# Delta-rule inverses held as two 64-row diagonal blocks and multiplied on diagonal quarters of TensorE

**Profiler page.** One profiled execution on the slowest core, in us unless ns is written; L12 is line 12 of the kernel. 1 busy time (PEld: TensorE's weight loads), 2 busy tenths in 40 slices (PEclk: granted clock), 3 DMA queues, 4 the chain that ended last, 5 costly groups with the idle time before them and its releaser, 6 DMA issues.

```text
span 1101.2 us, 13725 instructions
## 1 busy us (share of the span) xinstructions
PE 999.7 (91%) x5813; PEld 743.2 (67%) x5813; DVE 511.5 (46%) x786; ACT 351.9 (32%) x450; POOL 37.6 (3%) x68
## 2 busy tenths in 40 slices
PE   9989999999899984657868999999999999999996
PEld 7988787444446531313225788498999878989995
DVE  5973574263217201101027536455555656555654
ACT  3555301663104200101023525243434343434341
POOL 1400200011000000000000000000000000000000
PEclk9989999999999997888899999999999999999999
DMA  9723410144661899999996542344545444555510
GB/s 337 216 92 139 163 68 1 76 154 153 287 249 74 356 423 421 421 421 421 421 404 252 185 159 78 103 175 181 199 182 188 155 153 154 183 199 179 202 76 39
DMA packets 67126, 229.60 MB, mean 209 GB/s; under 512 B 4080, under 2 KB 5392, under 8 KB 54272
## 3 DMA queue, kind: packets, MB, share of 16 engines
q1 hardware_dynamic: 65216, 223.51, 53.2%
q0 software_dynamic: 1632, 5.26, 1.4%
q10 hardware_dynamic: 224, 0.07, 0.0%
HBM read 227.77 MB, written 1.05 MB: 208 GB/s over the span
## 4 chain that ended last, share of the span: by engine, by line
PE 75%; DMA 12%; DVE 9%; issue 2%; SPq 2%; ACT 1%; DVEq 0%; ACTq 0%
PE bank L1212 16%; PE bank L1223 16%; PE bank L995 5%; DMA ring<-in_expert_w_up 5%; PE bank L649 4%; DMA arena<-in_expert_w_up 3%; PE bank L1121 3%; PE bank L638 3%; PE bank L888 3%; PE bank L919 3%; PE bank L1188 3%; PE bank L625 2%; DMA arena<-in_expert_w_down 2%; DVE arena L1697 2%; PE bank L1126 2%
## 5 line engine op out<-in xcount | busy, mean ns | idle before, releaser
L2120 DVE TENSOR_TENSOR w_lo<-ring,w_hi 128x2048 fp32r<-128x2048 f32 x76 | 170.7, 2288 | 97.3 <-ACT w_hi L1509 97.3
L1509 ACT ACTIVATE w_hi<-ring 128x2048 fp32r<-128x2048 f32 x76 | 141.1, 1908 | 87.9 <-PE bank L1223 86.9
L1212 PE MATMUL bank<-xT_hi,w_hi 128*128 128x256 f32 x512 | 143.9, 281 | 2.6 <-DVE xT_lo L2108 2.6
L1212 PE MATMUL bank<-xT_hi,w_lo 128*128 128x256 f32 x512 | 143.5, 280 | 0.0
L1212 PE MATMUL bank<-xT_lo,w_hi 128*128 128x256 f32 x512 | 143.2, 280 | 0.0
L1223 PE MATMUL bank<-w_hi,hidden_lo 128*128 128x512 f32 x256 | 99.9, 390 | 0.0
L1223 PE MATMUL bank<-w_lo,hidden_hi 128*128 128x512 f32 x256 | 99.8, 390 | 0.0
L1223 PE MATMUL bank<-w_hi,hidden_hi 128*128 128x512 f32 x256 | 99.6, 389 | 0.0
L1212 PEld LDWEIGHTS bank<-xT_hi,w_hi 128*128 128x128 f32 x512 | 96.1, 188 | 3.5 <-issue 3.0
L1212 PEld LDWEIGHTS bank<-xT_lo,w_hi 128*128 128x128 f32 x512 | 96.5, 188 | 0.5
L1212 PEld LDWEIGHTS bank<-xT_hi,w_lo 128*128 128x128 f32 x512 | 96.0, 187 | 0.0
(11 more groups left out here) (482 smaller groups left out, 1658.6 us busy)
## 6 DMA issues: line engine op xcount, KB each, us to landing
ring<-in_mlp_w_up SPq DMA_DIRECT2D x32, 1024.0 KB, 6.4
ring<-in_mlp_w_down SPq DMA_DIRECT2D x32, 1024.0 KB, 6.7
ring<-in_w_in SPq DMA_DIRECT2D x22, 1024.0 KB, 7.4
ring<-in_expert_w_down SPq DMA_DIRECT2D x22, 1024.0 KB, 19.6
ring<-in_expert_w_gate SPq DMA_DIRECT2D x16, 1024.0 KB, 15.5
ring<-in_expert_w_up SPq DMA_DIRECT2D x16, 1024.0 KB, 17.2
arena<-in_expert_w_gate SPq DMA_DIRECT2D x15, 1024.0 KB, 12.3
arena<-in_expert_w_up SPq DMA_DIRECT2D x15, 1024.0 KB, 14.3
```

Of the source, the lines that this page charges most:

```text
L1212: last = mm(B[4 + (2 * j + pr) % 4][:, cc * SEQ:(cc + 1) * SEQ], w_[:, k * 512 + c * P:k * 512 + (c + 1) * P], x_[:, k, 0:SEQ], start=(k = ...
L1509: act(whi[:, n % 2, half], slot(u)[:, half], ACT.Copy).then_inc(S("split_hi"), 1)
L2120: tt(wlo[:, u % SLOTS, half], slot(u)[:, half], f32(whi[:, n % 2, half]), ALU.subtract).then_inc(S("split_lo"), 1)
```

**Starting point.**

| what | value |
|---|---|
| time of the profiled execution | 1103.02 us |
| span in the profile | 1101.2 us |
| TensorE matmul, busy | 999.7 us (91%) |
| VectorE, busy | 511.5 us (46%) |
| ScalarE, busy | 351.9 us (32%) |
| mean granted TensorE clock | 0.967 |
| DMA, two slices of 27.5 us from 138 to 193 us | 68 and 1 GB/s |
| share of the chain that ended last | TensorE 75%, DMA 12%, VectorE 9% |

**Reference program.**

```python
a = jnp.where(strict, jnp.einsum("bhnid,bhnjd->bhnij", k_beta, k) * lmask, 0.0)
m = a + jnp.eye(c, dtype=a.dtype)
u = lax.linalg.triangular_solve(m, v_beta, left_side=True, lower=True, unit_diagonal=True)
w = lax.linalg.triangular_solve(m, k_beta * jnp.exp(decay)[..., None], left_side=True, lower=True,
                                unit_diagonal=True)
```

**Change tried.** The first six levels never join the two 64-row halves of a matrix. Each half of XI, XIT and the masked product is now stored as 64 columns, the upper half's block on partitions 0 to 63 and the lower half's on 64 to 127. Every 128x128x128 product becomes two 64x64x64 products, on the diagonal quarters of the array, and the VectorE operations and the masks are half as wide. Two levels less are run for the meta matrix, and a last level joins the halves with one 64x64x64 product each way. ScalarE copies the blocks into a full-width XIT that GpSimd has zeroed. The diff is cut to its core.

```diff
+    row = r % (P // 2)
+    put["eye2"] = row == q
+    for i in range(LEVELS - 1):
         s = 1 << i
-        put[f"level{i}"] = ((r // s) % 2 == 1) & (q // s == r // s - 1)
+        put[f"level{i}"] = ((row // s) % 2 == 1) & (q // s == row // s - 1)
...
+    XIc, XITc = [cube(XI.rearrange("p c i -> p (c i)")[:, a * NM * HW:(a + 1) * NM * HW], NM) for a in range(2)]
+    TMc = cube(TM.rearrange("p c i -> p (c i)")[:, 0:NM * HW], NM)
...
+    INNER = LEVELS - 1
+    META_LEVELS = 4
+
+    def level_parts(lv):
+
+        return PARTS if lv < META_LEVELS else PARTS[0:2]
+
+    def inverse_count(lv, i=-1):
+
+        return 3 * min(lv, META_LEVELS) + 2 * max(0, lv - META_LEVELS) + i + 1
+
+    def with_rows(lv, i):
+
+        return lv < INNER if i < 2 else lv < META_LEVELS - 1
+
+    AX_BANK = B[0], B[1], B[6][:, 0:HW]
+    ROW_BANK = B[2], B[3], B[6][:, HW:2 * HW]
+    XAX_BANK = B[4], B[5], B[6][:, 2 * HW:3 * HW]
...
         pool.wait_ge(S("row_psum"), 6)
-        for c in range(NM):
-            nc.gpsimd.tensor_copy(XI[:, c, :], ident)
-            last = nc.gpsimd.tensor_copy(XIT[:, c, :], ident)
-        last.then_inc(S("stacked"), 1)
+        nc.gpsimd.memset(XIT[:, :, :], 0.0).then_inc(S("stacked"), 1)
...
         pe.wait_ge(S("chunk_act"), 3)
-        pe.wait_ge(S("stacked"), 2)
-        for lv in range(LEVELS):
-            for i, part in enumerate(PARTS):
+        for lv in range(INNER):
+            for i, part in enumerate(level_parts(lv)):
                 if lv:
-                    pe.wait_ge(S("inv_step"), 3 * (lv - 1) + i + 1)
+                    pe.wait_ge(S("inv_step"), inverse_count(lv - 1, i))
                 for j, c in enumerate(range(part.start, part.stop)):
-                    ax = B[i if i < 2 else 6][:, j * P:(j + 1) * P]
-                    last = mm(ax, AT[:, c, :], XI[:, c, :], start=True, stop=True) if lv else tr(ax, AT[:, c, :], ident)
+                    for rs in HALF_ROWS:
+                        ax = AX_BANK[i][rs, j * HW:(j + 1) * HW]
+                        last = mm(ax, AT[rs, c, rs], XIc[rs, c, :], start=True, stop=True) if lv else mm(ax, AT[rs, c, rs], C("ident")[rs, rs], start=True, stop=True)
                 last.then_inc(S("inv_ax"), 1)
-            for i, part in enumerate(PARTS):
-                pe.wait_ge(S("inv_masked"), 3 * lv + i + 1)
-                if 0 < lv < LEVELS - 1:
+            for i, part in enumerate(level_parts(lv)):
+                pe.wait_ge(S("inv_masked"), inverse_count(lv, i))
+                if lv and with_rows(lv, i):
                     for j, c in enumerate(range(part.start, part.stop)):
-                        mm((B[2], B[3], B[6][:, P:2 * P])[i][:, j * P:(j + 1) * P], XIT[:, c, :], TM[:, c, :], start=True, stop=True)
+                        for rs in HALF_ROWS:
+                            mm(ROW_BANK[i][rs, j * HW:(j + 1) * HW], XITc[rs, c, :], TMc[rs, c, :], start=True, stop=True)
                 for j, c in enumerate(range(part.start, part.stop)):
-                    xax = (B[4], B[5], B[6][:, 2 * P:3 * P])[i][:, j * P:(j + 1) * P]
-                    last = mm(xax, TM[:, c, :], XIT[:, c, :], start=True, stop=True) if lv else tr(xax, TM[:, c, :], ident)
+                    for rs in HALF_ROWS:
+                        xax = XAX_BANK[i][rs, j * HW:(j + 1) * HW]
+                        last = mm(xax, TMc[rs, c, :], XITc[rs, c, :], start=True, stop=True) if lv else mm(xax, TMc[rs, c, :], C("ident")[rs, rs], start=True, stop=True)
                 last.then_inc(S("inv_xax"), 1)
-
-        pe.wait_ge(S("inv_step"), 3 * LEVELS)
+        upper_, lower_ = HALF_ROWS
+        for i in range(NT):
+            pe.wait_ge(S("inv_step"), inverse_count(INNER - 1, i))
+            for j, c in enumerate(range(4 * i, 4 * i + 4)):
+                last = mm(AX_BANK[i][lower_, j * HW:(j + 1) * HW], AT[upper_, c, lower_], XIc[upper_, c, :], start=True, stop=True)
+            last.then_inc(S("inv_ax"), 1)
+        for i in range(NT):
+            pe.wait_ge(S("inv_masked"), inverse_count(INNER, i))
+            for j, c in enumerate(range(4 * i, 4 * i + 4)):
+                last = mm(XAX_BANK[i][upper_, j * HW:(j + 1) * HW], TMc[lower_, c, :], XITc[lower_, c, :], start=True, stop=True)
+            last.then_inc(S("inv_xax"), 1)
+
+        pe.wait_ge(S("chunk_act"), 6)
+        pe.wait_ge(S("inv_step"), inverse_count(LEVELS))
...
+        sc.wait_ge(S("stacked"), 2)
+        for i, ready in ((2, inverse_count(META_LEVELS - 1, 2)), (0, inverse_count(INNER - 1, 0)), (1, inverse_count(INNER - 1, 1))):
+            sc.wait_ge(S("inv_step"), ready)
+            for rs in HALF_ROWS:
+                last = act(XIT[rs, PARTS[i], rs], XITc[rs, PARTS[i], :], ACT.Copy)
+            last.then_inc(S("chunk_act"), 1)
...
         dve.wait_ge(S("stacked"), 2)
-        for lv in range(LEVELS):
-            for i, part in enumerate(PARTS):
+        for lv in range(INNER):
+            for i, part in enumerate(level_parts(lv)):
                 n = part.stop - part.start
-                dve.wait_ge(S("inv_ax"), 3 * lv + i + 1)
-                tt(TM[:, part, :], cube(B[i if i < 2 else 6][:, 0:n * P], n), masks(f"level{lv}", n), ALU.mult).then_inc(S("inv_masked"), 1)
-            for i, part in enumerate(PARTS):
+                dve.wait_ge(S("inv_ax"), inverse_count(lv, i))
+                tt(TMc[:, part, :], cube(AX_BANK[i][:, 0:n * HW], n), halves(f"level{lv}", n), ALU.mult).then_inc(S("inv_masked"), 1)
+            for i, part in enumerate(level_parts(lv)):
                 n = part.stop - part.start
-                dve.wait_ge(S("inv_xax"), 3 * lv + i + 1)
-                dve.wait_ge(S("inv_masked"), 3 * lv + i + 1)
+                dve.wait_ge(S("inv_xax"), inverse_count(lv, i))
+                dve.wait_ge(S("inv_masked"), inverse_count(lv, i))
                 if lv:
-                    dve.wait_ge(S("inv_step"), 3 * (lv - 1) + i + 1)
-                if lv < LEVELS - 1:
-                    tt(flat(XI[:, part, :]), flat(XI[:, part, :]), (B[2], B[3], B[6][:, P:2 * P])[i][:, 0:n * P] if lv else flat(TM[:, part, :]), ALU.subtract)
-                tt(flat(XIT[:, part, :]), flat(XIT[:, part, :]), (B[4], B[5], B[6][:, 2 * P:3 * P])[i][:, 0:n * P], ALU.subtract).then_inc(S("inv_step"), 1)
+                    dve.wait_ge(S("inv_step"), inverse_count(lv - 1, i))
+                if with_rows(lv, i):
+                    tt(XIc[:, part, :], XIc[:, part, :] if lv else halves("eye2", n), cube(ROW_BANK[i][:, 0:n * HW], n) if lv else TMc[:, part, :], ALU.subtract)
+                tt(XITc[:, part, :], XITc[:, part, :] if lv else halves("eye2", n), cube(XAX_BANK[i][:, 0:n * HW], n), ALU.subtract).then_inc(S("inv_step"), 1)
+        upper_, lower_ = HALF_ROWS
+        for i in range(NT):
+            dve.wait_ge(S("inv_ax"), inverse_count(INNER, i))
+            nc.vector.tensor_copy(TMc[lower_, PARTS[i], :], cube(AX_BANK[i][lower_, 0:4 * HW], 4)).then_inc(S("inv_masked"), 1)
+        for i in range(NT):
+            dve.wait_ge(S("inv_xax"), inverse_count(INNER, i))
+            ts(XIT[upper_, PARTS[i], lower_], cube(XAX_BANK[i][upper_, 0:4 * HW], 4), -1.0, None, ALU.mult).then_inc(S("inv_step"), 1)
```

More of the change, by code:

```diff
@@ L58 @@
 UNIT = 4096
-SQUARES = ["ident", "upper", "strict", "ones", "lower", "mupper", "mones"] + [f"level{i}" for i in range(LEVELS)] + ["neg", "iota", "rep"]
+SQUARES = ["ident", "upper", "strict", "ones", "lower", "mupper", "mones"] + ["neg", "iota", "rep"]
 VECTORS = ["emb_g", "emb_b", "mix0", "mix1", "mlp0", "mlp1", "ln2_g", "ln2_b", "ln1_g", "ln1_b"]
+HALVES = ["eye2"] + [f"level{i}" for i in range(LEVELS - 1)]
 SMALL = {"hmask": DN_H, "idx4": NG, "desc4": NG, "desc8": NE, "freq": HALF, "eps5": 1, "eps5a": 1, "eps6": 1, "one": 1, "zero": 1}
@@ L67, in const_layout @@
     at, out = 0, {}
-    for n, w in [("ident", P)] + list(SMALL.items()) + [(n, P) for n in SQUARES[1:]]:
+    for n, w in [("ident", P)] + list(SMALL.items()) + [(n, P) for n in SQUARES[1:]] + [(n, P // 2) for n in HALVES]:
         out[n] = (at, w)
@@ L89, in shape_constants @@
     }
-    for i in range(LEVELS):
+    row = r % (P // 2)
+    put["eye2"] = row == q
+    for i in range(LEVELS - 1):
         s = 1 << i
-        put[f"level{i}"] = ((r // s) % 2 == 1) & (q // s == r // s - 1)
+        put[f"level{i}"] = ((row // s) % 2 == 1) & (q // s == row // s - 1)
     for n, v in put.items():
         a, w = lay[n]
-        c[:, a:a + w] = v
+        c[:, a:a + w] = v[:, 0:w]
     bands = np.zeros((P, 4, 3, P), np.float32)
@@ L199, in build @@
     gB, bB = AT, XI
+    HW = P // 2
+    HALF_ROWS = slice(0, HW), slice(HW, P)
+    XIc, XITc = [cube(XI.rearrange("p c i -> p (c i)")[:, a * NM * HW:(a + 1) * NM * HW], NM) for a in range(2)]
+    TMc = cube(TM.rearrange("p c i -> p (c i)")[:, 0:NM * HW], NM)
     vnew, state = AT[:, 0:4, :], XI[:, 0:4, :]
@@ L439, in masks, with halves @@
         return C(name).unsqueeze(1).broadcast_to([P, n, P])
+    def halves(name, n):
```

(3 more changed lines are left out.)

**Estimate beforehand.** TensorE was taken to bound the inversion. Savings of 9.0 us (middle levels), 0.8 (meta matrix), 2.0 (last level) and 1.3 (first level), together 13 us, led to 1090 us, range 1085 to 1098 us.

**Effect.** Change in run time: -1.4%.

The kernel after takes 1088.08 us (median, 1086.62 to 1091.06), the kernel before beside it 1103.93 us. The ratio is 0.9856 with a 95% interval of 0.9838 to 0.9874, so some 16 us were won. The span of the profiled execution fell from 1101.2 to 1086.1 us.

What follows compares the result with a forecast made beforehand.

Steps and rivals of the forecast that it cites:

- Product and level: Middle levels of the inversion: a product takes 0.11 to 0.18 us, a level 4.5 us; five levels save 1.8 us each.
- The meta matrix: Inversion: the meta matrix's absence from two of the middle levels gives about 0.8 us.
- The last level and the handover: End of the inversion, up to the recurrence: falls from 5.1 to about 3.0 us, for 2.0 us.
- The first level: Start of the inversion, held by VectorE: its narrower operations give about 1.3 us.
- VectorE at 0.42 us an operation: VectorE in the inversion: an operation shrinks from 0.69 to about 0.42 us, and TensorE will wait for some of this.
- The saving should reach the end: Behind the inversion: later transfers move forward with TensorE, DMA being nearly idle, so the 13 us reach the kernel's end.
- The way to a slower kernel: Inversion: 108 short records make 5.8 us a level, VectorE waits add 1 us, TensorE's clock drops; 1106 us, slower: 0.03.

**Why the prediction was right, and which of its terms were off.**

The inversion is the stretch of the chain from the last product ahead of it to the first product of the recurrence behind it. It goes in seven levels, each with products on TensorE for all the matrices and the answers of VectorE to them; five of the seven are the middle ones, with three kinds of product. It took 41.75 us in the kernel before and 24.91 us in the kernel after, in the profiled executions.

The main cause of the 16 us: TensorE bounds the inversion, and it works on the two diagonal quarters at the same time. Eight quarter products take 0.475 us where the four full ones that they replace took 0.89. With whole-array products put between the runs so that the quarters could not overlap, eight quarter records took 1.04 us, as long as sixteen did (1.05 us) in the same instructions with the quarters alternating, both at a granted clock of 0.50; at a clock of 1.00, in the first microseconds of the same two inversions, it was 0.60 and 0.61 us. Without anything added, ordering the products in runs of 8 and up to 16 records of one quarter lengthened the inversion from 24.9 to 28.3 and 31.9 us, and the kernel took 1090.6 and 1095.5 us. One after another in one quarter a record takes 0.058 us at a clock of 1.00, and the 108 records of a level would take 6.3 us, as estimated from that; a level before took 6.33, so without overlap the products would have gained nothing. Whether the loading of weights or the passing of columns sets these 0.058 us, no run here separates.

Of the 16.8 us that the inversion lost, 13.5 are in the five middle levels, which the overlap serves. Another 2.6 are in the last level, whose products are not paired: it has 16 products of 64x64x64 where the kernel before had 18 of 128x128x128. The first level gave 0.8.

The Trainium skill, "TensorE: Matmul & The Clock Gate", section "The mechanism", says that tiles of the array on different rows overlap, since TensorE fetches weights for a free tile ahead of running products. These traces agree, with 0.475 us for 16 records on alternating quarters against 16 x 0.058 = 0.93 in one quarter. The same section holds that matmuls start strictly in program order. The trace of the kernel that ran all upper products of a line and then all lower ones differs: an upper product of the next line starts at 153.52 us, ahead of lower products that stand before it in the program and start at 153.57 and 153.63 us. The measurement decides.

The forecast was 1090 us within 1085 to 1098, and 1088.08 us were measured. That the two lie so close is in part luck: the inversion gave 3.7 us more than the 13.1 that the terms add up to, and 2.5 us, which were not in the forecast, were given back behind it. Step by step:

- Product and level. A chunk's product was put at 0.11 to 0.18 us and a level at 4.5 us. It took 4 x 0.030 = 0.12 us, and a level 3.4 to 3.5, but for the first of the five with 4.65. The level was the mis-sized term: the estimate leaned on products on half the rows, which had shown a speed-up of only 1.3 times, and the diagonal quarters gave 1.9. From the first middle level to the last, 31.94 us became 18.47 (139.19 to 157.66), 13.5 us saved where 9.8 had been forecast, meta part included.
- The meta matrix, absent from two levels, was to bring 0.8 us. The level without it is 0.13 us shorter (3.40 against 3.53), so 0.26 us for the two. Only its first product, four records or 0.12 us, had been on the chain; the others had run while TensorE waited for VectorE.
- The last level and the handover were to fall from 5.1 to 3.0 us. They fell to 2.47 (157.66 to 160.13).
- The first level was to save 1.3 us. From the last product ahead of it to the first middle level, 4.73 us became 3.97: 0.8 us.
- VectorE at 0.42 us an operation was right, and so was that TensorE would now wait for it, some 0.8 us a level, where it had hardly waited before. Its narrowing is the smaller part of the gain: with VectorE's old cost put back in added operations, the level took 4.25 us, the inversion 28.9 and the kernel 1092.3 us. So some 4 of the 16.8 us need the narrower operations, and the rest stands without them.
- The saving should reach the end. In the profiled executions 0.7 us was there before the inversion, which saved 16.8 us; 15.1 us arrived. The recurrence behind it gave back 1.4 us (18.21 to 19.65 us), as TensorE's granted clock fell to 0.50 for some 3 us. A second fall that the kernel before did not have in this place, at 284 to 287 us, gave back 1.1 more: the two groups of products around it took 31.15 us (283.06 to 314.21) against 30.06 (299.14 to 329.20). The products on the chain behind that came 14.9 to 15.5 us earlier than before, to the end; the first transfer of expert weights that the chain waits for began 14.9 us earlier (373.44 against 388.38).
- The way to a slower kernel was to be the doubled number of short instructions and a falling clock. The number did no harm: alternating quarter records took 0.030 us, not 0.054. The waits on VectorE came nearly as feared, 0.8 us a level for the 1 us put there. The clock stayed at 1.00 through the inversion and fell only behind it, in the two places just named.

What makes the clock fall behind the inversion is open. With full products filling the waits of the last level it stayed at 1.00, but so it did in three kernels that had the same last level with nothing in its waits (the one with added VectorE operations and the two with the products ordered in runs). The filled kernel took 1089.1 us, no less: its inversion was 1.6 us longer, 0.8 for the added products and 0.8 for a stop of TensorE in the first middle level (1.04 us against 0.23) that no row explains.

**What to carry to other kernels.**

Block-diagonal work of 64 rows ran here, in 32-bit floats, at nearly twice the speed (0.475 us against 0.89 for four matrices) as pairs of products on diagonal quarters, with neighbours in program order on different quarters; runs within one quarter lose it, the more the longer they are. Then look at the engine that answers, since its operations, hidden before, come onto the path: halve them along with the products. Take the speed-up of a tile from rows of its own shape, and widen the range where only a half-array shape is there to read.

**What was not expected of the hardware.**

- TensorE runs past the end of a run: with all lower products of a line ahead of the next line's upper ones, 16 records took 0.577 us and not 0.93, about six records of each run being overlapped. In runs of 16 the overlap per change of quarter was of the same size (32 records in 1.51 us).
- With products of the whole array with one column of data, two behind each eight alternating quarter products, the granted clock was 0.50 from about 141 us until behind the inversion (206.7 us), though TensorE's records covered 10.00 of every 10 us from 150 to 200 us. In the kernel with one such product behind each run of four, the clock was 0.50 from about 138.5 us on, and the inversion took 111.5 us against 24.9. What in these products holds the clock down is open. A busy TensorE in the profile is no sign of a full clock.
- The one-column products were dear by themselves: four records took 0.94 us at clock 0.50 behind alternating quarters, nearly as much as the sixteen quarter records ahead of them (1.05 us), and 0.54 us at clock 1.00.
